# Other constants in the model that orders the work, and a norm's two half-sums added on VectorE

### What is the reference?

```python
def rms_norm(x, w):
    xf = x.astype(jnp.float32)
    y = xf * lax.rsqrt(jnp.mean(xf * xf, axis=-1, keepdims=True) + EPS)
    return (y * w.astype(jnp.float32)).astype(x.dtype)
...
def mixer_block(...):
    hn = rms_norm(h, norm_mix)
    proj = hn @ w_in  # (N, T, IN_COLS)
    ...
    o, s_new = gla_mix(q, k, v, g_log, s_gla, gla_chunk)
    o = rms_norm(o, gla_norm) * jax.nn.silu(g_out.astype(jnp.float32).reshape(n, t, GLA_HEADS, GLA_HEAD_V))
    branch_a = o.reshape(n, t, GLA_VAL_DIM).astype(h.dtype) @ w_br_a
    ...  # two more branches, a gated merge, an output projection
def ffn_block(h, norm_ffn, w_ff1, w_ff2):
    hn = rms_norm(h, norm_ffn)
    a = jax.nn.relu(hn @ w_ff1)
    return h + (a * a) @ w_ff2
```

### What was edited?

Three constants of the scheduler's model are others: the model's DMA queues are free from 4000 ns on instead of from 0; a transfer's bytes are divided by 290 (SyncE's queue) and 245 (GpSimd's) instead of 310 and 233; and a result reaches an engine 150 ns after it is done instead of 60, except from TensorE to TensorE. In o_norm the squares are written as fp32 to the tile tmp4, VectorE adds the squares of a head's two halves and writes bf16, and one matmul of 256 columns sums them over the partitions, where two matmuls accumulated bf16 squares.

```diff
@@ -263,7 +263,7 @@
         last = {id(b): 0.0 for b in tiles_in_order}
         oldest = 0
         aset = None
-        dma_at = [0.0] * 5
+        dma_at = [4000.0] * 5
         order = []
         for n in nodes:
             if need[n.idx] == 0:
@@ -317,7 +317,7 @@
             if n.byts:
                 at0 = max(dma_at[e], s + occ)
                 other = dma_at[7 - e]
-                work = n.byts / (310.0 if e == 3 else 233.0)
+                work = n.byts / (290.0 if e == 3 else 245.0)
                 both = max(0.0, other - at0)
                 dma_at[e] = at0 + (both + work - both / 2 if work > both / 2 else work * 2)
                 fin = dma_at[e] + 2500.0
@@ -336,7 +336,7 @@
             order.append(n)
             for m in n.succ:
                 j = m.idx
-                t = fin + 60.0 if e != 0 or m.E is not PE else fin - n.lat
+                t = fin + 150.0 if e != 0 or m.E is not PE else fin - n.lat
                 if t > rdy[j]:
                     rdy[j] = t
                 need[j] -= 1
@@ -565,7 +565,7 @@
     glr = sba("glr", [128, 512], BF16, at(36))
     U = [sba(f"U{h}", [128, 256], F32, at(61 + h)) for h in range(4)]
     Sb = [sba(f"Sb{h}", [128, 256], BF16, at(65 + 0.5 * h)) for h in range(4)]
-    sqg = [sba(f"sqg{i}", [128, 4, 128], BF16, at(67 + i)) for i in range(2)]
+    sqg = [sba(f"sqg{i}", [128, 2, 128], BF16, at(67 + i)) for i in range(2)]
     tmp4 = [sba(f"tmp4_{i}", [128, 4, 128], F32, at(69 + 2 * i)) for i in range(2)]
     rsg = [sba(f"rsg{i}", [128, 256], F32, at(73 + i)) for i in range(2)]
     attT = [sba(f"attT{i}", [128, 4, 128], BF16, at(75 + i)) for i in range(2)]
@@ -880,10 +880,11 @@
         cnt2[0] += 1
         q, r, t4 = sqg[i], rsg[i], tmp4[i]
         ov = ps.t[:, :].rearrange("p (m t) -> p m t", m=4)
-        act(q.t[:, :, :], ov, AF.Square, [ps], [q])
+        act(t4.t[:, :, :], ov, AF.Square, [ps], [t4])
+        sq = t4.t[:, :, :].rearrange("p (h a) t -> p h a t", a=2)
+        tt(q.t[:, :, :], sq[:, :, 0, :], sq[:, :, 1, :], ALU.add, [t4], [q])
         p2 = psum(RECUR)
-        pe_group([(p2.t[:, 0:256].rearrange("p (h t) -> p h t", h=2), ones_bf.t[:, :],
-                   q.t[:, :, :].rearrange("p (h a) t -> p h a t", a=2)[:, :, a, :], a == 0, a == 1) for a in range(2)], [q, ones_bf], [p2])
+        pe_group([(p2.t[:, 0:256], ones_bf.t[:, :], q.t[:, :, :].rearrange("p h t -> p (h t)"), True, True)], [q, ones_bf], [p2])
         act(r.t[:, :], p2.t[:, 0:256], AF.Ln, [p2], [r], bias=EPS, scale=1.0 / 256)
         act(r.t[:, :], r.t[:, :], AF.Exp, [r], [r], scale=-0.5)
         for a in range(2):
```

### Where does the old version spend its time?

The page is one execution under the profiler, slowest core; times in us unless marked ns, Lnnn a source line. Parts: engine busy times, 40 slices in busy tenths (PEclk is TensorE's granted clock), DMA queues, the critical chain, the costliest instruction groups (busy, mean ns, idle before and its releaser), DMA issues.

```text
span 2416.7 us, 40952 instructions; the slowest of 8 cores (2408.0 to 2416.7 us)
## 1 busy us (share of the span) xinstructions
PE 2357.0 (98%) x13666; PEld 1249.5 (52%) x13666; DVE 1281.8 (53%) x2271; ACT 858.8 (36%) x1786; POOL 124.9 (5%) x167
## 2 busy tenths in 40 slices
PE   5999999999999999999999999999999999999998
PEld 3565555546445454545555545455554554545453
DVE  3786774344466443434656866644434744434355
ACT  3876743222233121212356657322222321111133
POOL 2021100000000000000000110000000000000000
PEclk9999999999999999999999999999999999999999
DMA  9553946255283050505272559341824422222112
GB/s 171 139 176 104 181 132 131 72 91 113 70 157 53 1 70 1 70 1 104 85 138 62 154 122 183 107 101 63 138 83 94 107 44 35 36 35 36 18 62 88
DMA packets 177652, 219.19 MB, mean 91 GB/s; under 512 B 13706, under 2 KB 161674, under 8 KB 174344
## 3 DMA queue, kind: packets, MB, share of 16 engines
q0 software_dynamic: 83152, 78.46, 23.8%
q1 hardware_dynamic: 94296, 138.12, 17.9%
HBM read 240.41 MB, written 55.05 MB: 122 GB/s over the span
## 4 chain that ended last, share of the span: by engine, by line
PE 89%; ACT 3%; DMA 3%; DVE 2%; issue 2%; POOL 0%; DVEq 0%; ACTq 0%; SPq 0%; POOLq 0%
PE ps L452 88%; PE ps L465 1%; DMA wring<-w_in 1%; ACT L415 1%; DMA xt<-xp 1%; DMA gla_s<-Sf 1%; DVE Sf L426 0%; ACT rsg L415 0%; DVE hx L426 0%; ACT go L415 0%; DMA Sf<-sgla 0%; DVE U L426 0%; DVE tmp L426 0%; DMA pool_s<-xptok 0%; DVE xn L426 0%
## 5 line engine op out<-in xcount | busy, mean ns | idle before, releaser
L452 PE MATMUL ps<-hn,wring 128*128 128x384 bf16 (+1 forms) x6400 | 1248.5, 348 | 2.6 <-ACT rsg L415 1.1
L452 PEld LDWEIGHTS ps<-hn,wring 128*128 128x128 bf16 x6400 | 623.4, 98 | 538.6 <-issue 7.9
L452 PE MATMUL ps<-wring,a 128*128 128x512 bf16 x2176 | 477.5, 379 | 0.2 <-DVE a L423 0.2
L415 ACT ACTIVATE rl<-ps 128x384 f32<-128x384 f32 (+1 forms) x320 | 170.6, 533 | 644.3 <-PE ps L452 538.2
L423 DVE TENSOR_TENSOR h<-h,ps 128x512 f32<-128x512 f32 x340 | 233.1, 687 | 257.1 <-PE ps L452 256.4
L452 PEld LDWEIGHTS ps<-wring,a 128*128 128x128 bf16 x2176 | 212.6, 98 | 253.1 <-issue 0.7
L423 DVE TENSOR_TENSOR a<-rl 128x384 bf16<-128x384 f32 (+1 forms) x320 | 195.6, 612 | 277.8 <-ACT rl L415 272.8
L415 ACT ACTIVATE sg<-ps 128x384 f32<-128x384 f32 (+1 forms) x240 | 128.1, 534 | 445.3 <-PE ps L452 313.4
L452 PE MATMUL ps<-wring,hn 128*128 128x512 bf16 (+1 forms) x952 | 192.7, 353 | 12.3 <-DMA wring<-w_in 10.8
L423 DVE TENSOR_TENSOR tmp<-sg,ps 128x384 f32<-128x384 f32 (+1 forms) x160 | 97.2, 608 | 155.2 <-ACT sg L415 81.5
L452 PE MATMUL ps<-OBs,wring 128*128 128x384 bf16 (+1 forms) x640 | 143.9, 347 | 0.0
(11 more groups left out here) (141 smaller groups left out, 1751.3 us busy)
## 6 DMA issues: line engine op xcount, KB each, us to landing
wring<-w_ff POOLq DMA_DIRECT2D x32, 1024.0 KB, 14.8
wring<-w_in POOLq DMA_DIRECT2D x29, 1024.0 KB, 16.3
Sf<-sgla SPq DMA_DIRECT2D x64, 256.0 KB, 3.8
gla_s<-Sf SPq DMA_DIRECT2D x64, 256.0 KB, 3.2
H4s<-H_d SPq DMA_DIRECT2D x12, 768.0 KB, 5.9
OBs<-OB_d SPq DMA_DIRECT2D x12, 768.0 KB, 5.0
h_d<-h SPq DMA_DIRECT2D x17, 512.0 KB, 3.2
h<-h_d SPq DMA_DIRECT2D x17, 512.0 KB, 8.1
```

The lines of the kernel that those rows point to most:

```text
L415: op(ACT, lambda: nc.scalar.activation(out=now(out), in_=now(in_), func=func, **kw), reads, writes, occ, 125.0, SETS.get(func))
L452: inst = nc.tensor.matmul(now(m[0]), m[1], m[2], start=m[3], stop=m[4], **kw)
```

### How fast was the old version?

| | before |
|---|---|
| time, median of 3 runs | 2421.77 us (2421.16 to 2514.57) |
| time of the profiled execution | 2417.76 us |
| its span on the slowest core | 2416.7 us |
| TensorE busy | 2357.0 us (98%) |
| VectorE busy | 1281.8 us (53%) |
| ScalarE busy | 858.8 us (36%) |
| GpSimd busy | 124.9 us (5%) |
| chain that ended last: TensorE | 89% |
| chain that ended last: DMA, ScalarE, VectorE | 3%, 3%, 2% |
| granted TensorE clock, mean of each core | 0.997 to 0.999 |

### What was expected?

The prediction took TensorE, busy 2357.0 of 2416.7 us, to bound the kernel. From 2421.8 us it took off 7.5 for matmuls and 3 for hand-overs, giving 2411 us, range 2398 to 2428.

### Did it help?

The edit saved 0.6% of the run time.

The changed kernel takes 2406.64 us, where the kernel before took 2421.21 us beside it: a ratio of 0.994, 95% interval 0.9924 to 0.9956, or 14.6 us less. In some executions the cores of one die show a lower granted clock and take longer: ratios and averages over cores (medians of the executions) leave these out, times are medians over all.

A forecast was written before the change was run, and what follows sets the result against it.

The forecast's parts named there:

- They are on the bounding engine: Summing matmuls of the norm: 68 of 136 with 256 columns leave TensorE, about 0.11 us each, saving 7.5 us.
- Perhaps 3 us back from hand-overs in the recurrence: Recurrence: the new order could move TensorE's idle time either way; perhaps 3 us were expected back from hand-overs.
- the bound of the forecast: Whole kernel: TensorE's idle time is 59.7 us, and no order of the work can win more than that.
- The addition was put at nothing on the path: Norm: VectorE's 68 additions take at most 32 us of its time, none of it put on the path.
- its rival: Norm: the addition holds its bank longer; if TensorE waited for all 32 us, 2446 us; no separate chance given.
- the start of the span would give little: First 60 us, holding 27.3 us of TensorE's idle time: it depends on transfers, so little gain was expected.

### Why was the prediction right in its number and wrong in its reasons?

The forecast was 2411 us, from 7.5 us for summing matmuls taken off TensorE and 3 us for the new order, with a range of 2398 to 2428 us; 2406.6 us lies well inside it. The number came near by luck: averaged over the cores, about 4 us belong to the matmuls and 13.5 to the order, so one term was too large and the other too small.

**The main cause is the order of the instructions that the scheduler laid.** With the summing matmul that the change took out issued again in every norm, and everything else of the changed kernel in its place, the kernel took 2412.0 us, a ratio of 0.9933 to the kernel before (0.991 to 0.9957); the changed kernel's is 0.993. No engine has less to do in it than in the kernel before, and averaged over the cores it is still 13.5 us shorter (2404.9 us against 2418.4). The other way round, with the new norm and every other line the same, a hand-over of 150 ns in the scheduler's model gives 2407.5 us and one of 60, 105, 160 or 240 ns gives 2441.0, 2432.2, 2434.2 and 2438.4 us. No instruction's work differs between these five, only the order and, laid with it, the PSUM bank of a tile. The old norm with the three new constants alone gains 10.9 us (ratio 0.9955).

**"They are on the bounding engine", so 68 matmuls at 0.11 us save 7.5 us: this step failed.** In the old order, with one of the two matmuls of each norm simply not issued and all else in place, the time was 2426.1 us against 2426.4 (ratio 0.9997, interval 0.9985 to 1.0008), so 0.7 us and no more than 3.6; averaged over the cores the span was 2.0 us shorter. On one core TensorE was 2.9 us less busy in the second layer's recurrence stretch (358 us, from its first gate matmul to the merge) and 2.6 us more idle. With the matmul put back into the changed kernel's order that stretch grew by 1.9 us for 34 matmuls, half of the estimate. So what failed is not the price of a matmul but that busy time taken off TensorE was counted as time won. TensorE's 98% was an average over long streams without waits and the recurrence, where TensorE soon waits for another engine. The Trainium skill, "TensorE: Matmul & The Clock Gate", section "Step-by-step: what each phase is for", says that in a stream a matmul costs about its number of columns and that one by itself cannot hide its fixed part. By it 256 columns would be an estimated 107 ns at 2.4 GHz, near the 0.11 us read from the feed-forward part; the trace is not far from it, with 2.9 us of busy time gone for 34 matmuls, 0.09 us each.

**"Perhaps 3 us back from hand-overs in the recurrence": the direction was right, the size was not.** The gain of the two recurrence stretches came to 5.2 us up to the first merge (391.4 to 386.2 us) and 7.2 us in the second layer (358.8 to 351.6 us). With the matmuls put back, 5.3 of the 7.2 us remain (353.5 us), and they are the order's, as no engine has less to do. Nor does the bound of the forecast hold, that no order can win more than TensorE's 59.7 idle us, though the gain stayed far below it: it takes the busy time as given, and the order changes that too. With the same instructions, 2318 or 2319 matmul records in the second recurrence stretch of one core, TensorE shows 344.0 us busy in the changed kernel and 356.0 with the new norm under the old constants. Busy time counts each moment once, so a matmul of 256 columns that stands alone counts with all of its 272 ns and one in a stream with about 0.11 us; and in 20 us of the second kernel in which TensorE was idle for 6.8 us the mean granted clock was 0.77. How much of the 12.0 us is the one and how much the other was not separated. The Trainium skill, "Perfetto Trace Analysis", section "Identifying the Most-Contended Engine", warns that the matmul busy share is no good measure of how close a kernel is to its best, since matmuls are pipelined; 344.0 and 356.0 us for the same work agree.

**The addition was put at nothing on the path, and its rival came true in its number only, and under the old constants.** The rival said that TensorE would wait for all of the addition, at 2446 us. The new norm with the three constants of before took 2445.9 us (ratio 1.0072), but not for that reason. On its slowest core TensorE was idle 15.8 us longer in the second recurrence stretch than before: 7.7 of them are waits for the norm's sum, root and products, 6.6 for the samples' states (loaded by DMA, cast by GpSimd, then used by TensorE). Another 5.7 us were busy time, at a mean clock of 0.97 where it had been 1.00. That it met 2446 is luck. In the changed kernel TensorE's waits for the norm on that core are 8.7 us in the whole run where they were 5.5, so the addition is nearly hidden there, not quite. The forecast treated order and norm as two terms of a sum. They are not: alone the constants give -10.9 us and the norm +17, which add up to about +6, and together they give -14.6.

**What stays open.** All four other hand-overs with the new norm, and the norm with the old constants, were slower than the kernel before, while both orders tried with the old norm were faster than any of those. Whether the addition makes most orders slower or these are poor draws wasn't separated: no run had the addition in an order held fixed against one without it. What the five slower ones share is that the samples' states come late: TensorE waits 8.4 to 15.0 us for them (medians of the cores), where it waits 0.3 to 3.1 us in the kernel before, in the old norm with the new constants and in the changed kernel. No run moved that chain alone, so that it is what makes them slow is not shown. That the start of the span would give little was right for the first 60 us, where TensorE's busy time went from 32.7 to 34.1 us.

### What carries over to other kernels?

When one list scheduler fixes the order of everything, a change of an instruction or of a constant of its model is a new draw of the order, and here two draws 10 ns apart in one constant differed by 27 us, more than the change itself was worth. So price an instruction with the order held fixed, by issuing it twice or not at all while the scheduler is told the same, and judge the order by trying several close settings before crediting the one that is kept. Here matmuls taken off the busiest engine, in stretches where it soon waits for another, gave back much less than their busy time.

### What did the runs show of the hardware that was not expected?

Idle time on TensorE came with longer busy time. Core 5 of the new norm under the old constants was idle 15.8 us longer in the second recurrence stretch than the kernel before (23.7 for 8.0 us), yet its stretch was 21.5 us longer, with 34 matmuls fewer: the other 5.7 us are busy time, at a mean granted clock of 0.97 where it had been 1.00. And 34 matmuls taken out of the old order in the same stretch gave back 0.3 us of the 2.9 us that TensorE was busy less on that core; 2.6 us turned into idle time.
